# 32 of 256 tokens on fetched expert rows, the products turned round, and VectorE splitting the second table's rows

**Profile.** How to read it: one execution, slowest core, us unless ns; L and a number is a source line. 1 busy time by engine, 2 the same in 40 slices (tenths; PEclk the granted TensorE clock), 3 DMA queues, 4 the chain that set the end, 5 groups by cost and what they waited for, 6 DMA issues and landing times.

```text
span 2156.3 us, 39034 instructions
## 1 busy us (share of the span) xinstructions
PE 2138.4 (99%) x13024; PEld 1891.9 (88%) x13024; DVE 1546.2 (72%) x2748; ACT 1207.9 (56%) x1988; POOL 703.6 (33%) x342
## 2 busy tenths in 40 slices
PE   8999999999999999999999999999999999999999
PEld 7777889999999988888877778899999999888887
DVE  5867869977777666666568678699767786666665
ACT  5855455477877533333367554555778785333332
POOL 1300016877777500000023000178777774000000
PEclk9999999999999999999999999999999999999999
DMA  6444554554444555555654445545545445555654
GB/s 239 155 142 144 195 172 151 181 181 157 164 161 161 177 192 191 191 193 194 195 199 156 140 148 194 166 156 183 172 163 165 163 160 180 191 193 191 191 194 155
DMA packets 103756, 377.13 MB, mean 175 GB/s; under 512 B 11760, under 2 KB 11760, under 8 KB 103152
## 3 DMA queue, kind: packets, MB, share of 16 engines
q1 hardware_dynamic: 102528, 371.24, 52.6%
q10 hardware_dynamic: 1136, 4.79, 0.6%
HBM read 374.94 MB, written 1.05 MB: 174 GB/s over the span
## 4 chain that ended last, share of the span: by engine, by line
PE 94%; DVE 3%; ACT 2%; issue 1%; DMA 0%; POOL 0%; ACTq 0%; SPq 0%; POOLq 0%; DVEq 0%
PE ps L517 28%; PE ps L519 28%; PE ps L518 28%; PE ps L869 3%; PE ps L525 3%; PE ps L527 1%; PE ps L536 1%; DVE w_lo L1299 1%; PE ps L652 1%; PE ps L830 1%; ACT w_hi L969 1%; PE ps L732 0%; PE ps L611 0%; DVE arena L1401 0%; DVE keep_lo L1422 0%
## 5 line engine op out<-in xcount | busy, mean ns | idle before, releaser
L1168 ACT ACTIVATE w_hi<-raw 128x1024 fp32r<-128x1024 f32 x512 | 523.5, 1054 | 438.6 <-PE ps L519 437.9
L502 POOL TENSOR_TENSOR w_lo<-raw,w_hi 128x1024 fp32r<-128x1024 f32 x264 | 634.1, 2417 | 267.9 <-ACT w_hi L1168 267.9
L517 PE MATMUL ps<-hT,w_hi 128*128 128x256 f32 x2048 | 580.1, 283 | 0.0
L518 PE MATMUL ps<-hT,w_hi 128*128 128x256 f32 x2048 | 579.6, 283 | 0.0
L519 PE MATMUL ps<-hT,w_lo 128*128 128x256 f32 x2048 | 579.6, 283 | 0.0
L517 PE MATMUL ps<-w_hi,wgt_hi 128*128 128x512 f32 x1024 | 398.5, 389 | 0.0
L518 PE MATMUL ps<-w_lo,wgt_hi 128*128 128x512 f32 x1024 | 398.4, 389 | 0.0
L519 PE MATMUL ps<-w_hi,wgt_lo 128*128 128x512 f32 x1024 | 398.4, 389 | 0.0
L518 PEld LDWEIGHTS ps<-hT,w_hi 128*128 128x128 f32 x2048 | 393.2, 192 | 0.0
L519 PEld LDWEIGHTS ps<-hT,w_lo 128*128 128x128 f32 x2048 | 393.2, 192 | 0.0
L517 PEld LDWEIGHTS ps<-hT,w_hi 128*128 128x128 f32 x2048 | 393.2, 192 | 0.0
(11 more groups left out here) (202 smaller groups left out, 2885.1 us busy)
## 6 DMA issues: line engine op xcount, KB each, us to landing
raw<-in_w_u SPq DMA_DIRECT2D x256, 512.0 KB, 3.4
raw<-in_w_v SPq DMA_DIRECT2D x256, 512.0 KB, 3.7
raw<-in_stream SPq DMA_DIRECT2D x192, 512.0 KB, 3.5
arena<-in_bias ACTq DMA_DIRECT2D x2, 1024.0 KB, 5.6
arena<-in_subk ACTq DMA_DIRECT2D x2, 1024.0 KB, 5.0
x<-in_x SPq DMA_DIRECT2D x4, 256.0 KB, 4.3
out<-x SPq DMA_DIRECT2D x4, 256.0 KB, 2.2
arena<-in_params ACTq DMA_DIRECT2D x2, 283.5 KB, 3.6
```

The source lines that it names most:

```text
L502: nc.gpsimd.tensor_tensor(w_lo[:, i, :], raw[:, i, :], w_hi[:, i, :].bitcast(F), ALU.subtract).then_inc(early_ready.sem, 1)
L517: mm(out_, left[0], right[0], start=start, stop=False, skip_group_check=group)
L518: mm(out_, left[0], right[1], start=False, stop=False, skip_group_check=group)
L1168: f(w_hi[:, slot, :], raw[:, slot, :], ACT.Copy).then_inc(hi_ready.sem, 1)
```

**Old kernel.**

| | before |
|---|---|
| time, median of 3 runs | 2163.23 us (2159.97 to 2164.56) |
| span of the profiled execution | 2156.3 us |
| TensorE matmul busy | 2138.4 us (99%) |
| VectorE busy | 1546.2 us (72%) |
| ScalarE busy | 1207.9 us (56%) |
| GpSimd busy | 703.6 us (33%) |
| share of TensorE in the chain that ended last | 94% |

**Reference program.**

```python
def peer(xn, wq, subkeys, u, v):
    ...
    q = (xt @ wq).reshape(T, PEER_HEADS, 2, PEER_HALF)
    s = jnp.einsum('thpc,phnc->thpn', q, subkeys).astype(jnp.float32)
    top_s, top_i = lax.top_k(s, PEER_TOPK)
    ...
    g = jax.nn.softmax(best_s, axis=-1)
    ...
        ub = u[eb]
        hid = jax.nn.gelu(jnp.einsum('td,thkd->thk', xb, ub), approximate=False)
        vb = v[eb]
        return jnp.einsum('thk,thkd->td', (gb * hid).astype(vb.dtype), vb)
```

**Modification.** The first 32 tokens leave the dense computation. Every matmul of both tables runs on the other 224 tokens. For the 32, GpSimd fetches 128 chosen rows at a time with an indirect DMA (32 transfers from each table in a layer, 128 rows of 4 KB each, on partitions of 4 experts x 32 tokens), into a ring of three buffers. VectorE takes the dot product of each with xs (the normed tokens), and later adds up the second table's rows. In the second table the matmul has the table's rows as its stationary side and the weights as its moving side (448 and then 224 columns), so that the output comes out with the tokens on the columns in eight banks, and is turned back by transposes at the end of the layer. ScalarE and not VectorE makes the high part of wgt there. VectorE splits the second table's tiles from the third pair on. 24 pairs and not 20 are early. The loops of the fill pairs on TensorE and of the second table on VectorE are written out.

```diff
 PAIRS = KEYS // 2
-EARLY = 20
+EARLY = 24
 FILL = PAIRS - EARLY
 N_EARLY = 2 * EARLY
 N_LAYER = N_STREAM + 4 * PAIRS
-N_POOL = N_EARLY + 2 * FILL + SLOTS
+N_U = N_EARLY + 2 * FILL
+N_POOL = N_U + SLOTS
 N_DVE = N_LAYER - N_POOL
-N_V = N_STREAM - SLOTS
-GROUPS = T // 4
-EXTRA = 38
+SPARSE = 32
+DENSE = T - SPARSE
+PARTS = P // SPARSE
+GROUPS = DENSE // 4
+RING = 4 * SPARSE // 32 - 1
+GATHERS = 2 * SPARSE
+STEPS = list(range(11, FILL - 1, 3))
+STEPS += [FILL + 2 + i for i in range(SPARSE - len(STEPS))]
+FIRST_SUM = STEPS[-1] + 3 - FILL
+STEPS += [FILL + FIRST_SUM + i for i in range(SPARSE)]
+DOUBLED = [(u * (GROUPS - FILL + 1)) // (FILL - 4) for u in range(FILL)]
...
+        spare = [view(KEYS * DENSE + D * i, D) for i in range(RING + 1)]
+        xs, ring = spare[2], spare[:2] + spare[3:]
...
+                def gather(q):
+                    table, s = (u_rows, q) if q < SPARSE else (w_v.rearrange("l p k n -> (l p k) n"), q - SPARSE)
+                    if q >= RING:
+                        pool.wait_ge(g_taken.sem, g_taken.at(layer, q - RING + 1))
+                        pool.sem_inc(seen_pool, 1)
+                    nc.gpsimd.indirect_dma_start(
+                        out=ring[q % RING], out_offset=None, in_=table,
+                        in_offset=bass.IndirectOffsetOnAxis(ap=row_of[:, s:s + 1], axis=0)
+                        ).then_inc(gathered[q % RING].sem, 16)
+                with pool.Fori(0, N_EARLY // SLOTS) as r:
                     for i in range(SLOTS):
                         pool.wait_ge(hi_ready.sem, hi_ready.at(layer, r * SLOTS + (N_STREAM + i + 1)))
                         pool.sem_inc(seen_pool, 1)
                         nc.gpsimd.tensor_tensor(w_lo[:, i, :], raw[:, i, :], w_hi[:, i, :].bitcast(F), ALU.subtract
                                                 ).then_inc(early_ready.sem, 1)
+                asked = RING
+                for pair in range(FILL):
+                    for e in range(2):
+                        n = N_EARLY + 2 * pair + e
+                        split_e(n, n % SLOTS)
+                    if pair == 4:
+                        pool.wait_ge(rows_known.sem, rows_known.at(layer, 1))
+                        pool.sem_inc(seen_pool, 1)
+                        for q in range(RING):
+                            gather(q)
+                    while pair > 4 and asked < GATHERS and STEPS[asked - RING] + 2 <= pair:
+                        gather(asked)
+                        asked += 1
+                for pair in range(PAIRS):
+                    if pair < 2:
+                        for e in range(2):
+                            split_e(N_U + 2 * pair + e, 2 * pair + e)
+                    while asked < GATHERS and STEPS[asked - RING] + 2 <= FILL + pair:
+                        gather(asked)
+                        asked += 1
...
-                        last = product(ps[:, 2 + k, e * T:(e + 1) * T],
+                        last = product(ps[:, 2 + k, e * DENSE:(e + 1) * DENSE],
                                        [w[:, 2 * k + e, kc * P:(kc + 1) * P] for w in (w_hi, w_lo)],
-                                       [h[:, kc, :] for h in (hT_hi, hT_lo)], start=(kc == 0), stop=(kc == KC - 1))
+                                       [h[:, kc, SPARSE:T] for h in (hT_hi, hT_lo)],
+                                       start=(kc == 0), stop=(kc == KC - 1))
...
+                def expert_chunk(k, e, c, first=False):
+                    dims = slice(c * P, (c + 1) * P)
+                    mm(ps[:, c, 0:2 * DENSE], w_hi[:, 2 * k + e, dims], wgt[:, k, e, :, :].rearrange("p a b -> p (a b)"),
+                       start=first, stop=False, skip_group_check=True)
+                    return mm(ps[:, c, 0:DENSE], w_lo[:, 2 * k + e, dims], wgt[:, k, e, 0, :],
+                              start=False, stop=False, skip_group_check=True)
+                pe.wait_ge(kept_done.sem, kept_done.at(layer, GROUPS))
+                pe.wait_ge(wgt_ready.sem, wgt_ready.at(layer, 1))
+                for e in range(2):
+                    pe.wait_ge(early_ready.sem, early_ready.at(layer, pool_v(0, e) + 1))
+                    for c in (0, 1, 4, 5, 6, 7):
+                        expert_chunk(0, e, c, first=(e == 0))
+                pe.wait_ge(fill_used.sem, fill_used.at(layer, FILL))
+                pe.sem_inc(seen_pe, 1)
+                for e in range(2):
+                    for c in (2, 3):
+                        last = expert_chunk(0, e, c, first=(e == 0))
+                last.then_inc(v_mm.sem, 1)
+                def expert_out(p, k, signal, n):
                     pe.wait_ge(wgt_ready.sem, wgt_ready.at(layer, p + 1))
                     for e in range(2):
                         pe.wait_ge(signal.sem, signal.at(layer, n + (e + 1)))
-                        for t in range(TT):
-                            for half in range(2):
-                                last = product(ps[:, 4 + 2 * t + half, :],
-                                               [w[:, k, e * T + t * P:e * T + (t + 1) * P] for w in (wgt_hi, wgt_lo)],
-                                               [w[:, 2 * k + e, half * 512:(half + 1) * 512] for w in (w_hi, w_lo)],
-                                               start=(first and e == 0), stop=False,
-                                               group=True)
+                        for c in range(KC):
+                            last = expert_chunk(k, e, c)
                     last.then_inc(v_mm.sem, 1)
...
+                expert_out(1, 1, early_ready, pool_v(1, 0))
                 with pe.Fori(1, PAIRS // 2 - 1) as it:
-                    for k in range(2):
-                        expert_out(it * 2 + k, k, it * SLOTS + (N_V + 2 * k))
-                expert_out(PAIRS - 2, 0, N_DVE - 4)
+                    expert_out(it * 2, 0, w_ready, it * 4 + dve_v(0, 0))
+                    expert_out(it * 2 + 1, 1, w_ready, it * 4 + dve_v(1, 0))
+                expert_out(PAIRS - 2, 0, w_ready, dve_v(PAIRS - 2, 0))
                 pe.wait_ge(wgt_ready.sem, wgt_ready.at(layer, PAIRS))
                 pe.wait_ge(w_ready.sem, w_ready.at(layer, N_DVE))
+                def out_transposes(n):
+                    pe.wait_ge(outT_ready.sem, outT_ready.at(layer, n + 1))
+                    for c in (2 * n, 2 * n + 1):
+                        last = transposes(ps[:, c, :], outT[:, c, :], 2)
+                    last.then_inc(outT_mm.sem, 1)
                 for n in range(4):
-                    t, half = n % 2, n // 2
-                    for e in range(2):
-                        last = product(ps[:, 4 + 2 * t + half, :],
-                                       [w[:, 1, e * T + t * P:e * T + (t + 1) * P] for w in (wgt_hi, wgt_lo)],
-                                       [w[:, 2 + e, half * 512:(half + 1) * 512] for w in (w_hi, w_lo)],
-                                       start=False, stop=(e == 1), group=True)
+                    for c in (2 * n, 2 * n + 1):
+                        for e in range(2):
+                            last = expert_chunk(1, e, c)
                     last.then_inc((v_part if n < 3 else v_mm).sem, 1)
-                    if n in (1, 2) and layer + 1 < LAYERS:
-                        norm_transposes(lambda n: x_there(n, layer + 1), (n - 1,))
+                    if n == 2:
+                        out_transposes(0)
+                for n in range(1, 4):
+                    out_transposes(n)
+                    if n == 2 and layer + 1 < LAYERS:
+                        x_there(1, layer + 1)
+                        norm_transposes(lambda n: x_there(n, layer + 1), (0, 1))
...
+                def round_weights(it, k, at):
+                    act.wait_ge(v_mm.sem, v_mm.at(layer, it * 2 + (k - 1)))
+                    act.sem_inc(seen_act, 1)
+                    f(wgt[:, k, :, 0, :], G[:, bass.ds(it * 4 + at, 2), :], ACT.Copy).then_inc(wgt_hi.sem, 1)
+                    for e in range(2):
+                        split_e(2 * k + e, it + (N_STREAM + N_U) // SLOTS, v_mm, it * 2 + (k - 1))
+                with act.Fori(1, EARLY // 2) as it:
                     for k in range(2):
-                        for e in range(2):
-                            split_e(2 * k + e, it + (N_STREAM + N_EARLY + 2 * FILL) // SLOTS, v_mm, it * 2 + (k - 1))
+                        round_weights(it, k, KEYS - N_EARLY + 2 * k)
+                act.wait_ge(g_taken.sem, g_taken.at(layer, SPARSE))
+                act.sem_inc(seen_act, 1)
+                f(hid, hid, ACT.Gelu, scale=scale_of).then_inc(hid_gelu.sem, 1)
+                with act.Fori(EARLY // 2, PAIRS // 2) as it:
+                    for k in range(2):
+                        round_weights(it, k, 2 * k - 2 * EARLY)
+                for n in range(4):
+                    done, count = (v_part, n + 1) if n < 3 else (v_mm, PAIRS)
+                    act.wait_ge(done.sem, done.at(layer, count))
+                    act.sem_inc(seen_act, 1)
```

(164 more changed lines are left out.)

108 lines of the change are left out of this document (57 added, 51 removed).

**Estimate beforehand.** TensorE was taken to bound the kernel in all three stretches. From 2163 us, 158 us removed (82, 68 and 8) and 42 us given back made 2047 us; the prediction was 2045 us, range 2012 to 2095 us.

**Outcome.** Faster: a run takes 3.7% less time than it did.

| | before | after |
|---|---|---|
| time, median | 2161.8 us (2159.97 to 2164.56, 4 runs) | 2082.4 us (2079.86 to 2085.62, 4 runs) |
| ratio, 95% interval | | 0.9634 (0.9619 to 0.9649) |
| span of the profiled execution | 2156.3 us | 2078.1 us |
| TensorE matmuls | 13024 | 14016 |

The account below looks back on a forecast made before the run.

Parts of the forecast that it names:

- one-hot groups: TensorE: sixteen fewer one-hot groups of four matmuls were to save 8 us.
- a column costs about 0.415 ns and an instruction about 13 ns more: TensorE matmul cost in both tables, taken from 119 ns at 256 columns and 225 ns at 512.
- the first table's term: First table on TensorE: 6144 matmuls lose 32 columns each, 13.3 ns apiece, 82 us saved.
- The second table's term: Second table on TensorE: a pair falls from 5.4 to 4.88 us, saving 68 us over 128 pairs.
- The tightest is the DMA: Second table: 1.57 MB a pair while rows are fetched, 322 GB/s against 332 at most; 20 us allowed.
- VectorE the limit: Second table: VectorE has 4.2 us of work in a pair of 4.88 us, so it fits with little slack.
- The fill stretch, 10 us allowed: Fill stretch: a pair with its groups falls from about 6.4 to 5.75 us; 10 us allowed as ScalarE fills up.
- ScalarE near 90%: Fill stretch: ScalarE, 80% busy before, rises to nearly 90%; 10 us allowed.
- The turn at the layer's end: Each layer's end: copy, addition, transposes and addition to x stand in a row, an estimated 6 us a layer given back.
- just holds: Early stretch: GpSimd needs 4.8 us a pair for its tiles against TensorE's 5.1 us, so it keeps up.
- Over 6.1 us a pair by late fetches: Late fetches hold TensorE in 108 pairs, giving back over 130 us, about 2180 us; slower was given 0.05.

**Why the prediction was right in its direction and 37 us too low.**

The kernel took 2082.4 us (ratio to before 0.963, 0.962 to 0.965). The forecast was 2045 us with a range up to 2095: the time lies inside it, on the slow side. The forecast had about 158 us removed and 42 us given back; measured were about 113 (51 and 54 us in the two tables, and 8 us for the one-hot groups, sixteen at the 0.48 us that one takes) and 35 (11 us in the turns, 13 us of waits in the second table, 7 us in the fill pairs, and 4 us ahead of the tables that the change doesn't make). So the miss is the gain, 45 us too large in the forecast; what was given back came out 7 us better than allowed.

**The main cause of the gain**, right in kind: TensorE bounds the kernel before and after (99% and 98% busy), and it streams fewer columns. In the first table a matmul comes every 112 ns instead of 120, from start to start, and in the second a pair of tiles takes 5.01 us instead of 5.44. By stretches the first table is 52 us shorter over both layers and the second 41 us.

**The step that failed: "a column costs about 0.415 ns and an instruction about 13 ns more".** From two widths (256 columns in 119 ns, 512 in 225) a line was drawn and carried down to 224 columns, which gave 106 ns. The two readings were a little short, as a window's count includes matmuls already running when it opens; by start times they are 120.0 and 226.6 ns, and the line gives 107. The measured 112 ns lie on neither line. With 192 columns the first table's matmuls stood 112 ns apart as well, and the kernel took 2081.4 us. With 224 columns in the kernel before, and nothing else of the change, they again stood 112 ns apart. With 64 instead of 128 stationary columns loaded and the same 224 streamed, they stood 102 ns apart, and the kernel took 2059.8 us. So at 224 and at 192 columns the load of the 128 stationary columns, one for each matmul, sets the pace and not the stream. (The run with 64 also wrote half the output partitions; that this plays no part was not tested.) This made the first table's term 6144 x 8.3 = 51 us and not 82. The Trainium skill, TensorE: Matmul & The Clock Gate, section Back-to-back issue gap, says that the spacing of a stream of loads and matmuls is set by both; its section LDWEIGHTS gives a load as the number of stationary columns over 1.2 ns, an estimated 107 ns for 128 columns. The 112 ns measured agree with that within 5 ns. By the same rule 64 columns would take an estimated 53 ns. The 102 ns measured there would then be the stream's, 93 ns at 0.415 ns a column and 9 more; this is argued, as no run changed the streamed columns with 64 loaded.

The same holds in the second table, where a wide matmul (448 columns) and a narrow one (224) alternate. Together they took 313 ns and not the 305 of the forecast; narrowing the narrow one to 192 columns left the 313 ns and gave 2084.2 us in all; loading half the stationary columns brought 307 ns for the two (303 where nothing was fetched), and 2063.1 us. The reading that fits the sum is that only the next load is made during a matmul, so that the long stream of the wide one doesn't help the load that stands behind the narrow one. The starts of the loads fit it, 108 and 205 ns apart in turn, and 109 and 204 with the narrow matmul at 192 columns. The starts of the matmuls do not show such a split (212 and 101 ns, and 227 and 87 with 192 columns). That only one load runs ahead is argued and was not tested by itself. The second table's term became 128 x 0.42 = 54 us and not 68 (5.44 us a pair before, 5.02 in the kernel without fetched rows).

**"The tightest is the DMA", 20 us allowed for late tiles and rows: wrong in cause.** The DMA did rise, to a share of 0.91 at 311 GB/s, but TensorE waited for nothing in those 50 us. Without any fetched rows (210 GB/s) the pair took the same 5.01 us. Nor was VectorE the limit, as forecast: 4.35 us of work in a pair of 5.01. What the second table gave back came from order, not from bandwidth: 4.7 us a layer where VectorE adds the sum of the fetched rows to x (7 us in seven instructions) ahead of the next pair's weights, 3 us of it wait and the rest the halved clock behind it, and 1.6 us a layer where GpSimd waits for a free fetch buffer before it splits a tile. The kernel without fetched rows, at 2059.9 us, has neither.

**The fill stretch, 10 us allowed: about right in size, 7 us, by the same test, and by luck.** The cause named, ScalarE near 90%, wasn't it: without the fetched rows ScalarE is as busy (42.17 of 50 us) and the waits are gone. TensorE's waits there, 5.1 us in eight, all ended with a multiplication on VectorE, which had the dot products to do as well; that these and not the fetches beside them are to blame is read from that row, since both were left out together.

**The turn at the layer's end (copy, addition, transposes, addition to x), 6 us a layer: right.** Measured 7.2 us between the layers, with a restart at half clock behind it, and 3.7 us at the end, 11 us for 12.

**GpSimd "just holds" in the early stretch: right in effect.** Its tiles take 4.8 us a pair and TensorE's 48 matmuls take 5.36, not 5.1, so it had more room than forecast. The 24 early pairs, which the forecast didn't price, carry something: the kernel before with 224 columns in the first table and its 20 early pairs waits 3.96 us a layer for the choice of the experts and then runs at a lowered clock, and ends at 2124.6 us, 38 us below before and not the 51 of its narrower matmuls.

**Over 6.1 us a pair by late fetches**, the strongest way to a slower kernel, did not come: the fetched rows were taken one block each 5.01 us, in step with the pairs.

**What to carry to other kernels.**

A matmul that loads a new 128-column stationary side each time has two prices, the stream's and the load's, and roughly the larger counts: 112 ns at 192 and at 224 columns. Where the two are close the spacing lies a little above both: 120 ns at 256 columns, with the stream an estimated 102 + 32 x 0.415 = 115 ns. So draw no line from wide matmuls down to narrow ones. The busy share of the weight loads in the profile is no sign of which price counts: it was 50.00 of 50 us at 256 columns, where 32 columns fewer saved 8 ns, and 50.00 at 224, where 32 fewer saved nothing. A run that streams fewer columns, and one that loads fewer, tell it. When columns get few, more work under each load (as in the wide matmul here, whose moving side holds both parts) should be worth more than fewer columns. And where a side computation is added up on an engine that also feeds TensorE, its closing step is better cut up or put behind the last feed: 7 us in one piece cost 4.7 us a layer, part of it by the clock. That remedy was not run.

**What the runs showed of the hardware that was not expected.**

- The spacing of matmuls with 128 stationary columns, from start to start, was 112 ns for 192 and for 224 streamed columns, 120 ns for 256 and 227 ns for 512; with 64 stationary columns and 224 streamed it was 102 ns.
- After TensorE had been idle for 2.97 us its granted clock was 0.75 in the 5 us window of the restart, and 448 and 224 columns took about 0.6 us together instead of 0.31; after a wait of 3.96 us it was 0.66, and after the three waits of the turn 0.66 as well. After a wait of 1.61 us it stayed at 1.00.
- An indirect DMA of 128 rows of 4 KB held GpSimd for 0.94 to 1.24 us in nearly all cases (median 1.14 and 1.18 us for the two tables), and the loads and fetches together reached 311 GB/s at a share of 0.91 without TensorE waiting in those 50 us.
- With 64 stationary columns in the second table a pair took 4.91 us while rows were fetched and 4.85 us behind the last fetch; with 128 it took 5.01 us in both. So the fetches, or VectorE's work on what they bring, had a small cost that the loads of 128 columns hid; no run says which of the two.
